# Rebuilding the head of each sequence in a retention and forgetting-attention trunk

### What does this kernel compute?

```python
D_MODEL, BATCH, SEQ, DEPTH, MEM_LEN, D_FF = 1024, 16, 2048, 2, 256, 4096

def rmsnorm(x, g):
    return x * rsqrt(mean(x * x, axis=-1) + 1e-6) * g

def rotary(x, positions):                       # q and k of the retention layer, d = 128
    ang = positions[..., None] * 10000.0 ** (-arange(0, d, 2) / d)
    x1, x2 = x[..., :d // 2], x[..., d // 2:]
    return concat([x1 * cos(ang) - x2 * sin(ang), x1 * sin(ang) + x2 * cos(ang)])

for i in range(DEPTH):                          # layer 0: retention, layer 1: forgetting attention (fox)
    h = rmsnorm(x, g_pre_mix[i])
    if i == 0:
        q, k, v, gate, mq = split(h @ w_in_ret)
        r = retention(rotary(q), rotary(k), v)  # 6 heads of 128, chunks of 128
        self_out = groupnorm(r) * silu(gate)
    else:
        q, k, v, f, mq = split(h @ w_in_fox)
        self_out = forgetting_attention(q, k, v, log_sigmoid(f + b_forget))   # 12 heads of 64
    mk, mv = split(rmsnorm(mem, g_mem[i]) @ w_mem_kv[i])    # 256 memory tokens
    mem_out = softmax(mq @ mk.T / 8) @ mv                   # 4 heads of 64
    x = x + rmsnorm(concat([self_out, mem_out]) @ w_out[i], g_post_mix[i])
    h = rmsnorm(x, g_pre_mlp[i])
    x = x + rmsnorm(relu(h @ w_up[i]) ** 2 @ w_down[i], g_post_mlp[i])
```

### What was edited?

The rotary angles are computed in 512-column tiles that hold two blocks, one on each half of the partitions. Sine and cosine go out to a table `rtab` in device memory and come back into `cosT` and `sinT`, for the first sequence at its start, for the second during layer 0's up-projection of the first. The memory norm is computed once per sequence for both layers, and both layers' memory keys and values are made inside the retention loop. In the last layer each residual tile is added into its scratch tile, stored from there, and the same tile of the next sequence loaded; the down-projection's second half also carries the norms of the next sequence's first two blocks. The fox layer's start is reordered by blocks.

```diff
+PI = ("RL", "R1")
+MW0 = ("M0", "M1", "M2", "M3")
+MW1 = ("N0", "N1", "N2", "N3")
+ROT_STEPS = ("a0", "a1", "k0", "k1", "k2", "r0", "r1") + tuple(f"{c}{i}" for i in range(2) for c in "yghlue")
     def tail(s, l, gi, b, oc):
-        P.take(FS, ("tail", s, l, gi, b, oc), (xt_sem(gi, b, oc), (s, l, gi, b, oc)))
-        P.add("tail", s, l, gi, b, oc)
+        key = ("tail", s, l, gi, b, oc)
+        P.take(FS, key, (xt_sem(gi, b, oc), (s, l, gi, b, oc)))
+        if gi == 3 and l == layers[-1]:
+            P.holder[P.spot[key]] = (("out_" + P.spot[key], (s, b, oc)),)
+        P.add(*key)
...
     def norm_sq(s, l, gi, b, c0):
         if c0 == 0:
-            if b >= 2:
-                flush()
+            while late and late[0][3] <= b:
+                drain(1)
...
+    def rot(s, g, i):
+        if i == 0:
+            P.take(PI, ("posi", s, g), ("rot", (s, g, "k2")))
+            ring = ("S0", "S1", "T0") if s == 0 and g == 1 else FS
+            for j, name in enumerate(("ang", "kf", "y0")):
+                P.take(ring, (name, s, g), (f"rtab{j}_{g}", s))
+        P.add("rot", s, g, i)
+        if i == len(ROT_STEPS) - 1:
+            P.add("rsin", s, g)
...
     def retention(s, l):
-            if U and U[0] == 0:
-                rot(s, U[1])
-                norm(s, l, 0, [U[1]])
+            if s == 0 and j < NBLK:
+                norm(s, l, 0, [j])
+            elif j < 2:
+                drain(8)
+            elif j < NBLK:
+                norm(s, l, 0, [j])
+            if j == 2:
+                mem_norm(s)
+                mem_kv(s, 0)
+                P.open(MW1, ("mem1", s), ("memh", (s, 1, 7)))
+            elif j == 4:
+                mem_kv(s, 1)
...
     def fox(s, l):
-        for b in range(NBLK):
-            for part in range(2):
-                fill("k", 0, b, part)
+        P.add("fset", s)
+        drain(8)
+        forget(0)
+        forget(1)
+        block("k", 0)
+        block("k", 1)
+        norm(s, l, 0, [2])
+        drain(8)
+        block("v", 0)
+        block("v", 1)
+        norm(s, l, 0, [3])
+        ...
+        forget(2)
+        forget(3)
+        block("k", 2)
+        block("k", 3)
...
     def mlp(s, l, nxt):
                 drain(1)
+                if half == 1 and l == layers[0] and s + 1 < n_seq and f >= 17:
+                    for _ in range(4):
+                        if turns:
+                            rot(s + 1, *turns.pop(0))
             flush()
-            if half == 1 and last:
-                for b in range(2):
-                    P.add("store", s, b)
-                if s + 1 < n_seq:
-                    for b in range(2):
-                        P.add("load", s + 1, b)
...
                 for b in (0, 1):
-                    early += norm_groups(s, nxt, 0, b)
-                    normed.add((s, nxt, 0, b))
+                    early += norm_groups(*nxt, 0, b)
+                    normed.add((*nxt, 0, b))
...
+    for g in range(2):
+        for i in range(len(ROT_STEPS)):
+            rot(0, g, i)
     for s in range(n_seq):
-        for b in range(NBLK):
-            if not (s > 0 and b < 2):
-                P.add("load", s, b)
         for l in layers:
-            mem_kv(s, l)
             if l % 2 == 0:
-                flush()
                 before = [("dn", (s - 1, layers[-1], 1, 7, 3))] if s else []
+                for b in range(NBLK):
+                    P.add("rtab", s, b)
+                if s:
+                    P.add("memT", s)
+                    P.open(MW0, ("mem0", s), *before)
...
 sync engine:
-                elif kind == "store":
-                    s, b = k
-                    for oc in range(8):
-                        w.wait_ge(xt_sem(3, b, oc), (s, layers[-1], 3, b, oc))
-                    sp.dma_start(out=out_d[s][:, :, bsl(b)]..., in_=xT[:, :, bsl(b)])
+                elif kind == "tail" and k[2] == 3 and k[1] == layers[-1]:
+                    s, l, gi, b, oc = k
+                    t, full = at("tail", *k), "out_" + P.spot[("tail", *k)]
+                    w.wait_ge(xt_sem(gi, b, oc), (s, l, gi, b, oc))
+                    sp.dma_start(out=out_d[s][oc, :, bsl(b)], in_=t[:]).then_inc(*M.at(full, (s, b, oc), 16))
+                    if s + 1 < n_seq:
+                        sp.dma_start(out=xT[:, oc, bsl(b)], in_=xT_d[s + 1][oc, :, bsl(b)]).then_inc(*M.at(f"xin{b}", s + 1, 16))
+                elif kind == "rsin":
+                    s, g = k
+                    for j, name in enumerate(("ang", "kf", "y0")):
+                        w.wait_ge("sin", (s, g, (2, 0, 1)[j]))
+                        sp.dma_start(out=rtab_d[s, g, j], in_=at(name, s, g)[:]).then_inc(*M.at(f"rtab{j}_{g}", s, 16))
+                elif kind == "rtab":
+                    s, b = k
+                    if s > 0:
+                        w.wait_ge("dn", (s - 1, layers[-1], 1, 7, 3))
+                    g, p0 = b // 2, 64 * (b % 2)
+                    for q0, dst, j in ((0, cosT, 0), (64, cosT, 0), (0, sinT, 1), (64, sinT, 2)):
+                        ins = sp.dma_start(out=dst[q0:q0 + 64, bsl(b)], in_=rtab_d[s, g, j][p0:p0 + 64, :])
+                        ins.then_inc(*M.at(f"rope{b}", s, 16))
```

More of the change, by code:

```diff
@@ L333, in norm, with mem_norm @@
                 norm_do(*g)
-            drain(4)
-    def mem_kv(s, l):
[L337 to L341, removed]
+    def mem_norm(s):
+        P.take(SC, ("mss", s), ("mrs", (s, "ln")))
+        P.take(RS, ("mrs", s), ("memh", (s, 1, 7)))
+        for c in range(8):
+            P.take(FS, ("msq", s, c), ("mss", (s, c)))
+        P.add("memn", s)
+    def mem_kv(s, l):
+        ring = MW1 if l else MW0
         for u in range(2):
-            P.take(PB, ("mk", s, l, u), ("mkc", (s, l, u)))
+            P.take(SC, ("mk", s, l, u), ("mkc", (s, l, u)))
             P.add("mk", s, l, u)
-            P.weight(W3, ("mk", l, u), s, ("mk", (s, l, u)))
+            P.weight(ring, ("mk", l, u), s, ("mk", (s, l, u)))
         for u in range(2):
             for kt in range(2):
-                P.take(SM, ("mv", s, l, u, kt), ("mvd", (s, l, u, kt)))
+                P.take(SC, ("mv", s, l, u, kt), ("mvd", (s, l, u, kt)))
                 P.add("mv", s, l, u, kt)
-            P.weight(W3, ("mv", l, u), s, ("mv", (s, l, u, 1)))
+            P.weight(ring, ("mv", l, u), s, ("mv", (s, l, u, 1)))
     def mem_attn(s, l):
@@ L459, in fox @@
             last[tile[:4]] = i
[L460 to L466, removed]
         def fill(t, p, b, part):
@@ L488, in fill, with block, forget @@
                     P.weight(W4, (t, l, p), s, ("f" + t, (s, p, b)))
-        for b in range(NBLK):
+        def block(t, b):
             for part in range(2):
-                fill("k", 0, b, part)
+                fill(t, 0, b, part)
+        def forget(b):
+            if b == 0:
+                P.take(AB, ("fl", s), ("fadd", s))
+            P.add("fl", s, b)
+            if b == 3:
+                P.weight(W4, ("f", l, 0), s, ("fl", s))
+        P.add("fset", s)
[9 more added lines that the diff above has]
+        norm(s, l, 0, [3])
+        for i in range(3):
+            P.take(FQ, ("fqz", s, i), ("fqz", (s, i)))
+            P.add("fqz", s, i)
+        forget(2)
+        forget(3)
+        block("k", 2)
+        block("k", 3)
         P.take(AB, ("tb", s), ("carry", (s, NT - 2)))
@@ L495, in fox @@
         P.add("fsum", s)
-        for b in range(NBLK):
-            for part in range(2):
-                fill("v", 0, b, part)
+        block("v", 2)
+        block("v", 3)
         for g in range(NBLK):
@@ L501, in fox @@
             P.add("frow", s, g)
-        for b in range(2):
-            for part in range(2):
-                fill("q", 0, b, part)
+        block("q", 0)
+        block("q", 1)
         n = len(tiles)
@@ L557, in out_proj, with mlp @@
                 late.append((s, l, 1, b, oc))
-    def mlp(s, l, last, nxt):
+    def mlp(s, l, nxt):
+        turns = [(g, i) for g in range(2) for i in range(len(ROT_STEPS))]
         for half in range(2):
@@ L613, in mlp @@
                     late.append((s, l, 3, 2 * half + b, oc))
+    P.open(("W0", "W1", "W2"), "start")
+    P.add("pos", 0, 0)
+    P.add("pos", 0, 1)
     P.add("const",)
-    P.add("preload",)
+    for b in range(NBLK):
+        P.add("load", b)
+        if b == 0:
+            P.add("cin",)
+            P.open(MW0, ("mem0", 0), ("cbf", "ones"))
+        if b == 1:
+            P.add("memT", 0)
+    for g in range(2):
+        for i in range(len(ROT_STEPS)):
+            rot(0, g, i)
     for s in range(n_seq):
-        for b in range(NBLK):
-            if not (s > 0 and b < 2):
-                P.add("load", s, b)
         for l in layers:
-            mem_kv(s, l)
             if l % 2 == 0:
-                flush()
                 before = [("dn", (s - 1, layers[-1], 1, 7, 3))] if s else []
+                for b in range(NBLK):
+                    P.add("rtab", s, b)
+                if s:
+                    P.add("memT", s)
```

(126 more changed lines are left out.)

142 lines of the change are left out of this document (50 added, 92 removed).

### What did one profiled run look like?

One profiled execution on the slowest core, in us unless ns is written; L12 is line 12 of the kernel. 1 busy time (PEld: TensorE's weight loads), 2 busy tenths in 40 slices (PEclk: granted clock), 3 DMA queues, 4 the chain that ended last, 5 costly groups with the idle time before them and its releaser, 6 DMA issues.

```text
span 4154.2 us, 60177 instructions; the slowest of 8 cores (4130.9 to 4154.2 us)
## 1 busy us (share of the span) xinstructions
PE 3538.4 (85%) x19144; PEld 1667.7 (40%) x19144; DVE 1527.7 (37%) x2581; ACT 1857.3 (45%) x3237; POOL 838.2 (20%) x1084
## 2 busy tenths in 40 slices
PE   2498899998788989999825989999968888899996
PEld 1255344443444434444312643444434444344443
DVE  2565442322433335232235654414134333342312
ACT  1466632221489863222024665312215889632220
POOL 0165121211300012121112641212112000121211
PEclk8699899998899999999957998999988999999998
DMA  5144044544110114456441440545441102044554
GB/s 135 26 83 86 12 64 67 74 72 71 16 16 11 17 18 59 66 91 129 80 100 39 85 82 1 72 66 74 67 68 19 15 13 29 3 66 66 90 92 86
DMA packets 135596, 241.62 MB, mean 58 GB/s; under 512 B 17536, under 2 KB 21632, under 8 KB 135296
## 3 DMA queue, kind: packets, MB, share of 16 engines
q0 software_dynamic: 94176, 171.48, 29.6%
q1 hardware_dynamic: 41120, 66.30, 5.7%
HBM read 367.12 MB, written 16.78 MB: 92 GB/s over the span
## 4 chain that ended last, share of the span: by engine, by line
PE 72%; DVE 7%; ACT 7%; issue 6%; DMA 5%; POOL 1%; SPq 1%; DVEq 0%; ACTq 0%; POOLq 0%
PE pb L1038 22%; PE pb L1028 21%; PE pb L805 9%; PE pb L1015 5%; PE pb L978 4%; PE pb L991 3%; ACT scrB L1182 2%; PE pb L832 2%; DMA mixT_s<-scrF 2%; PE pb L968 2%; DMA wr_s<-wall 2%; PE pb L888 1%; POOL xT_s L1563 1%; DVE scrF L1355 1%; ACT rl_s L1136 1%
## 5 line engine op out<-in xcount | busy, mean ns | idle before, releaser
L1028 PE MATMUL pb<-hT_s,wr_s 128*128 128x512 bf16 x4096 | 900.9, 384 | 17.0 <-DMA wr_s<-wall 17.0
L1548 POOL DMA_DIRECT2D wr_s<-wall x591 | 316.3, 535 | 2256.1 <-PE pb L1038 805.7
L1028 PEld LDWEIGHTS pb<-hT_s,wr_s 128*128 128x128 bf16 x4096 | 402.9, 98 | 512.6 <-issue 39.7
L1292 ACT ACTIVATE scrB<-pb 128x512 bf16<-128x512 f32 x512 | 305.6, 597 | 601.2 <-PE pb L1028 599.8
L1182 ACT ACTIVATE scrB<-pb,small_s 128x512 bf16<-128x512 f32 x960 | 526.1, 631 | 52.4 <-PE pb L994 23.0
L1038 PE MATMUL pb<-mixT_s,wr_s 128*128 128x512 bf16 x2048 | 478.7, 389 | 0.0
L1038 PE MATMUL pb<-u2hi_s,wr_s 128*128 128x512 bf16 x2048 | 454.5, 379 | 0.7 <-DMA wr_s<-wall 0.7
L1298 ACT ACTIVATE scrB<-pb 128x512 bf16<-128x512 f32 x128 | 76.4, 597 | 720.6 <-DVE hT_s L1533 720.5
L1015 PE MATMUL pb<-scrB,u2hi_s 128*128 128x512 bf16 x960 | 331.2, 347 | 78.9 <-ACT scrB L1182 65.6
L1533 DVE CAST hT_s<-pb 128x512 bf16<-128x512 f32 x128 | 82.5, 686 | 842.5 <-PE pb L1038 842.5
L1038 PEld LDWEIGHTS pb<-mixT_s,wr_s 128*128 128x128 bf16 x2048 | 203.9, 100 | 254.7 <-issue 24.9
(11 more groups left out here) (162 smaller groups left out, 4189.8 us busy)
## 6 DMA issues: line engine op xcount, KB each, us to landing
wr_s<-wall POOLq DMA_DIRECT2D x591, 256.0 KB, 3.9
mixT_s<-scrF SPq DMA_DIRECT2D x192, 128.0 KB, 2.4
xT_s<-xT SPq DMA_DIRECT2D x8, 2048.0 KB, 18.5
outT<-xT_s SPq DMA_DIRECT2D x8, 2048.0 KB, 9.7
u2hi_s<-wall POOLq DMA_DIRECT2D x63, 256.0 KB, 5.5
u2hi_s<-memT SPq DMA_DIRECT2D x32, 128.0 KB, 6.6
rl_s<-pos SPq DMA_DIRECT2D x8, 256.0 KB, 3.9
rsd<-tab_s SPq DMA_DIRECT2D x64, 1.0 KB, 1.7
```

Source lines behind the costliest of these rows:

```text
L1028: ins = pe.matmul(pb[:], lhsT=wu[:, k, :], rhs=hT[:, k, bsl(b)], start=k == 0, stop=k == 7)
L1292: act.activation(out=r[:], in_=at("up", *k)[:], func=AF.Relu).then_inc(*M.at("relu", tuple(k)))
L1548: pool.dma_start(out=buf[slot], in_=wall_d[wall_idx[unit]]).then_inc(*M.at(f"w_{slot}", n, 16))
```

### What were the times without the change?

| | |
|---|---|
| time, median of 3 runs | 4155.55 us (4153.93 to 4360.93) |
| profiled execution: time / span | 4156.1 us / 4154.2 us |
| spans of the 8 cores | 4130.9 to 4154.2 us |
| PE / DVE / ACT / POOL busy | 85% / 37% / 45% / 20% of the span |
| PE busy, 0 to 200 us | 68.59 us; granted clock 0.51 to 0.76 from 50 us on |
| PE busy, 2075 to 2250 us | 58.45 us; granted clock 0.50 to 0.77 |
| chain that ended last | PE 72%, DVE 7%, ACT 7%, issue 6%, DMA 5% |

### What happened to the run time?

Run time went down by 4.0%.

The changed kernel takes 3993.28 us (median of 4 runs, 3985.84 to 4135.41) against 4156.66 us for the kernel before in the same comparison: ratio 0.9603, 95% interval 0.9581 to 0.9625, or about 163 us less.

The account below looks back on a forecast made before the run. TensorE bounds the middle of every stage, but where the change acts mostly waits for serial preparation of the retention input. Savings 80 + 57 + 24 - 5 = 156 us; predicted 3995 us, range 3930 to 4055 us.

Parts of the forecast that it names:

- first head: First sequence's start: all angles first, memory keys behind block two, fourth block near 135 us instead of 192.06: 57 us saved.
- second head: Second sequence's start: fourth block's projections 100 to 140 us after the down-projection instead of about 201: 80 us saved.
- case for a slower kernel: One sync queue, three buffers: each head stalls 100 us more, up-projection weights starve, end near 4165 us; slower: 0.03.
- first two blocks' projections: Second sequence's start: blocks normalized under the down-projection, so projections can start right after 2056 us; about 22 us per block.
- last 16 residual tiles: Second sequence's start: each tile with store and load over three buffers, some 35 us in all, partly overlapped with queue issues.
- table and memory issues: Second sequence's start: issues on the sync queue, about 20 us, partly overlapped with the residual tiles.
- fox starts: Fox layers: blocks 0 and 1 projected in the gap before the key projections, memory keys already there: 12 us each, 24 together.
- Added weight waits under the up-projection: Up-projection: more waiting for weights while stores and loads run tile by tile, plus 5 us.
- the second sequence's angles: Tables for the second sequence computed ahead under the up-projection; no cost given for this.

### Why was the prediction right, and where its reasons were not?

**The main cause is the rotary chains' leaving the series path of the two heads.** In the kernel before, each of the four blocks of a sequence passed a position load and a chain of 19 dependent vector steps, 12.4 us, before its norm; TensorE could start the block only behind them. With the angles put back into the heads and everything else kept as changed, the first head took 467.5 instead of 405.3 us and the second 441.4 instead of 373.5 us, and the kernel was 1.0% faster than the kernel before instead of 4.0%: some 120 of the 163 us saved were lost again.

**The total, 163 us against 156 us forecast, is closer than the terms.** Its errors cancel. The second head saved 14 us more than forecast, but the norms moved under the down-projection, which had no price in the forecast, cost 12.6 us there. The last layers' up-projections got shorter by 11 us instead of longer by 5 us, but the angles moved under another up-projection, again without a price, cost 11.5 us. That much of the agreement is luck. The prediction's own sum, 156 us from 4155.55 us, gives 3999.6 us and not the 3995 us that it names; and its case for a slower kernel, 4165 us, does not follow from its terms, as 100 us more in each of two heads would give about 4195 us.

**The second head** was forecast to save 80 us, with the fourth block 100 to 140 us after the down-projection. On the slowest core the block came at 106 us, where it had come at 201 us, and the head fell by 94 us. Two steps within it were off. The first two blocks' projections were to start right after the down-projection, but the first began 18 us after it: TensorE waited 17.3 us for the projections' weights, which the prediction did not mention. And the last 16 residual tiles were mis-sized: with the 20 us of table and memory issues ahead of them on the sync queue they held the chain until some 63 us after the down-projection, not 35 to 55 us (by how far the two overlap). Undoing the tile-wise transfers and early norms alone lengthened the head by 19 us and shortened the last down-projection of the first sequence by 13 us, so this part is the smaller one.

**The first head** was forecast to save 57 us, with the fourth block near 135 us. It fell by 56.5 us, and the fourth block started at 134.30 us. About 22 us were forecast for each block; the rounds took 18 us, and 33 us where the memory keys stand between.

**The fox starts** (from the last down-projection matmul to the first fox score) were forecast to save 12 us each, for two reasons taken together: blocks 0 and 1 would be projected while the residual tiles are added, and the memory keys would already be there. They saved 13.7 and 12.4 us, but the first reason failed and the second was worth more than the whole. With the old order of these starts restored they were shorter still, 77 instead of 82 us; with layer 1's memory keys put back as well they were 95 us again. The keys' move gave 18 us each, and the new order took 5 us of it, because 16 us of memsets stood in GpSimd's queue ahead of the residual additions. With the memsets moved behind the additions the starts fell to 74 us, and the order was worth 3 us.

**Added weight waits under the up-projection**, forecast at 5 us, did not come: the last layers' second up-projections got 5 to 6 us shorter, and with whole-block stores and loads back they were 4 to 5 us longer than in the changed kernel. In the kernel before, TensorE waited 9.3 us for weights in three pieces in one of these stretches; in the changed kernel 4.8 us in seven.

**A cost that the prediction left out**: it took the second sequence's angles as hidden under layer 0's up-projection. They lengthened it from 113.3 to 124.8 us, and with them left out it was 113.3 us again. The vector engine had room on average, busy for 66.4 of 126 us, but each batch of steps delays a squaring, and the relu buffers behind it run dry; TensorE waited 5.2 us for them, and the rest went with a granted clock of 0.95 instead of 1.00 in the stretch.

**What stays open**: the parts do not add up exactly. With the angles put back, the first head also got a position load of 17.64 us behind the input loads, which can account for up to 10 of its 62 us. What the move of layer 0's memory keys from the front of the head into the retention loop is worth by itself was not tested.

### What carries over to other kernels?

Look first for serial preparation at the head of a loop, where one engine's dependent chain stands before every block; computing it earlier pays even when it goes out to memory and back. Work put "under" another stage still takes its place in an in-order queue: here it cost 11 us under the up-projection, and 16 us of memsets ahead of the additions ate more than a better order of blocks saved. A total that comes out right can hide terms that cancel. A forecast term can come out right for the wrong reason, and only undoing that one part shows it.

### What was not expected of the hardware?

A GpSimd memset of 4096 bf16 elements per partition took the same on one partition as on 64. The groups of GpSimd's instructions in the changed kernel from 965 to 985 us (line, engine, operation, partitions x elements, count | busy us, mean ns of one | idle before):

```profile
L1669 POOL MEMSET u2hi_s<- 64x4096 bf16 x2 | 7.0, 3506 | 0.2
L1671 POOL MEMSET u2hi_s<- 1x4096 bf16 x2 | 7.0, 3504 | 0.2
```

So setting a single row of ones cost as much as zeroing half of the buffer, 7 of the 16 us that stood ahead of the additions.
